# First step's experts chosen and gathered in two halves, second tile's output and row made inside the first four steps, queries in the score banks

## What was changed

- The first h2 row is written in two halves of 512 columns. PE transposes each half as it comes, ACT copies it, and the first query's eight matmuls wait for the half they read.
- DVE reads the first step's scores straight from PSUM in the key search, in place of ACT's copies of them.
- The first step's experts are chosen in two halves: after the best eight pairs are found, `first_indices(0)` makes their indices; the other eight pairs and `first_indices(1)` follow. POOL waits for `idx_ready` once for every eight gathers.
- The output and h2 row of tile 1 (`h2_piece(1, ...)`) move from ahead of the loop into steps 0 to 3. The inverse roots of tiles 1 to 3 are taken together in step 3, and the rows' last piece follows there. The squares on ACT move with them.
- The matmuls of tile 3's output begin at slot 10 of step 0 in place of slot 6, in banks 2 and 3. Queries lie in the score banks 6 and 7, in columns that scores don't use, in place of banks 2 and 3.
- The constants that place DVE's and ACT's code change.

```diff
-FIRST_LATER = 6
+FIRST_LATER = 10
+Y2_BANK = (0, 2, 4, 2)
-DVE_SLOT, ACT_SLOT = 31, 96
+DVE_SLOT, ACT_SLOT = 19, 105
...
+        def query_out(h):
+            return ps[6 + h % 2][:, 2 * NKEYS:2 * NKEYS + P]
...
             with pool.Fori(0, STEPS // 2, 1) as i:
                 for e in range(2):
-                    pool.wait_ge(idx_ready, 2 * i + e + 1)
-                    pool.sem_inc(pool_go, 1)
                     for n in range(TOPK):
+                        if n % EIGHT == 0:
+                            pool.wait_ge(idx_ready, 4 * i + 2 * e + n // EIGHT + 1)
+                            pool.sem_inc(pool_go, 1)
                         pool.wait_ge(slot_free, 2 * TOPK * i + TOPK * e + n + 1)
...
-            pe.wait_ge(h2_ready, 1)
-            transpose_h2(h2[:, 0, :], 0)
+            for b in range(2):
+                pe.wait_ge(h2_ready, b + 1)
+                for k in range(4 * b, 4 * b + 4):
+                    last = nc.tensor.transpose(ps[b][:, (k % 4) * P:(k % 4 + 1) * P],
+                                               h2[:, 0, k * P:(k + 1) * P], ident[:, :])
+                last.then_inc(half_tr if b == 0 else h2_tr, 1)
             pe.wait_ge(v_ready, NJ)
-            for n in range(2):
-                wout2_mm(1, 1, n)
+            wout2_mm(1, 1, 0)
             pe.wait_ge(wq_in, 16)
             pe.wait_ge(keys_in, 16)
-            pe.wait_ge(h2T_ready, 2)
-            query(0, 0)
-            wout2_mm(1, 1, 2)
+            for k in range(KD):
+                if k % 4 == 0:
+                    pe.wait_ge(h2T_ready, k // 4 + 1)
+                last = mm(ps[0][:, 0:P], lhsT=wq[:, k, 0:P], rhs=h2T[:, k, :], start=(k == 0), stop=(k == KD - 1))
+            last.then_inc(q_mm, 1)
+            wout2_mm(1, 1, 1)
...
             pe.wait_ge(q_copied, 2)
+            pe.wait_ge(score_ready, 2)
             score(1)
             for half in range(2):
                 for n in range(1 - half, 8):
                     wout2_mm(2, half, n)
-            pe.wait_ge(y2_read, 2)
...
-                        query(h, 2 + h % 2)
+                        pe.wait_ge(score_ready, 2 * HEADS * t + 2 * h)
+                        query(h, query_out(h))
                     if n == 5:
                         pe.wait_ge(q_copied, HEADS * t + h + 1)
-                        pe.wait_ge(score_ready, 2 * HEADS * t + 2 * (h - 1))
                         score(h)
...
                     if later and k in range(0, 4 * KD, 2):
                         if k == 0:
-                            pe.wait_ge(y2_read, 3)
+                            pe.wait_ge(y2_read, 2)
                         wout2_mm(3, k // 2 // KD, k // 2 % KD)
...
-            copy_h2T(1, 0)
-            copy_q(0, 0, 1)
-            copy_score(0)
-            copy_q(1, 1, 2)
+            for b in range(2):
+                act.wait_ge(*((half_tr, 1), (h2_tr, 1))[b])
+                nc.scalar.copy(h2T[:, 4 * b:4 * b + 4, :],
+                               ps[b][:, :].rearrange("p (k f) -> p k f", k=4)).then_inc(h2T_ready, 1)
+            copy_q(0, ps[0][:, 0:P], 1)
+            copy_q(1, ps[1][:, 0:P], 2)
...
-            root_of_squares(xres[:, 1, :], junk2, NT + 3)
+            late_rows = {(0, 12): 1, (2, 2): 2, (2, 15): 3}
+            late_root = (3, 1)
...
-                stt(hrow, hrow, stats[:, 14:15], ada[:, 3, :], ALU.mult, ALU.add).then_inc(h2_ready, 1)
+                for half in range(2):
+                    c = slice(half * T, (half + 1) * T)
+                    stt(hrow[:, c], hrow[:, c], stats[:, 14:15], ada[:, 3, c], ALU.mult, ALU.add).then_inc(h2_ready, 1)
...
+            def first_indices(half):
+
+                r = slice(EIGHT * half, EIGHT * half + EIGHT)
+                ts(ab[:, r, 0], bpos[:, r], 4, None, ALU.logical_shift_right)
+                ts(ab[:, r, 1], bpos[:, r], TOPK - 1, None, ALU.bitwise_and)
+                dve.drain()
+                nc.vector.tensor_copy(abf[:, r, :], ab[:, r, :])
+                dve.drain()
+                tt(hot[:, r], abf[:, r, :].unsqueeze(3).to_broadcast([P, EIGHT, 2, TOPK]),
+                   iota16[:, :].unsqueeze(1).unsqueeze(1).to_broadcast([P, EIGHT, 2, TOPK]), ALU.is_equal)
+                dve.drain()
+                tt(hot[:, r], hot[:, r], topf[:, :, :].unsqueeze(1).to_broadcast([P, EIGHT, 2, TOPK]), ALU.mult)
+                dve.drain()
+                nc.vector.tensor_reduce(idxf[:, r], hot[:, r].rearrange("p k c a -> p k (c a)"), AX.X, ALU.add)
+                dve.drain()
+                nc.vector.tensor_copy(idx[:, 0, r], idxf[:, r]).then_inc(idx_ready, 1)
...
-            dve.wait_ge(score_ready, 2)
+            dve.wait_ge(score_mm, 1)
             for c in range(2):
                 for piece in range(3):
-                    key_piece(c, piece)
-            for piece in range(5):
-                pair_piece(piece)
-            for piece in range(4):
-                index_piece(piece, 0)
+                    key_piece(c, piece, (score_out(0, 0), score_out(0, 1)))
+            pair_piece(0)
+            pair_piece(1)
+            dve.drain()
+            first_indices(0)
+            pair_piece(2)
+            pair_piece(3)
+            dve.drain()
+            ts(best[:, :], best[:, :], top1[:, 0:1], None, ALU.subtract).then_inc(best_ready, 1)
+            first_indices(1)
             dve.wait_ge(half_tanh, 1)
             gate_piece(0, 0)
             gate_piece(1, 0)
             dve.drain()
-            for piece in range(5):
-                h2_piece(1, piece)
             dve.wait_ge(score_ready, 4)
...
-            late_h2 = {(0, 1): (2, 0), (0, 4): (2, 1), (0, 10): (2, 2), (1, 0): (2, 3), (1, 8): (2, 4),
-                       (2, 9): (3, 0), (2, 11): (3, 1), (2, 14): (3, 2), (3, 1): (3, 3), (3, 8): (3, 4)}
+            late_h2 = {(0, 1): (1, 0), (0, 3): (1, 1), (0, 8): (1, 2), (0, 13): (1, 3),
+                       (1, 8): (2, 0), (1, 10): (2, 1), (1, 13): (2, 2), (2, 0): (2, 3),
+                       (2, 9): (3, 0), (2, 11): (3, 1), (2, 13): (3, 2), (3, 0): (3, 3),
+                       (3, 8): (1, 4), (3, 10): (2, 4), (3, 12): (3, 4)}
```

More of the change, by code:

```diff
@@ L44 @@
 TOPK = 16
+EIGHT = 8
 NKEYS = 128
@@ L276, in mixers_and_peer @@
         vec_go = sem("vec_go")
+        half_tr = sem("half_tr")
         best_ready, half_tanh, idx_ready = map(sem, ("best_ready", "half_tanh", "idx_ready"))
@@ L357, in _ @@
             sp.dma_start(wq.rearrange("p k f -> p (k f)"), w_q).then_inc(wq_in, 16)
-            sp.wait_ge(h2_ready, NT)
+            sp.wait_ge(h2_ready, NT + 1)
             sp.dma_start(fing, row_on_all(final_g)).then_inc(fing_in, 16)
@@ L563, in wout2_mm @@
             def wout2_mm(t, half, n):
-                bank = ps[(0, 2, 4, 4)[t] + half]
+                bank = ps[Y2_BANK[t] + half]
                 k = W_OUT2_ORDER[n]
@@ L597, in transpose_h2, with query @@
                 last.then_inc(h2_tr, 1)
-            def query(h, bank):
+            def query(h, dst):
                 for k in range(KD):
-                    last = mm(ps[bank][:, 0:P], lhsT=wq[:, k, (h % HEADS) * P:(h % HEADS + 1) * P],
+                    last = mm(dst, lhsT=wq[:, k, (h % HEADS) * P:(h % HEADS + 1) * P],
                               rhs=h2T[:, k, :], start=(k == 0), stop=(k == KD - 1))
@@ L626, in _ @@
             score(0)
-            for n in range(3, 6):
+            for n in range(2, 6):
                 wout2_mm(1, 1, n)
@@ L632, in _ @@
                     wout2_mm(1, half, n)
-            query(1, 1)
+            query(1, ps[1][:, 0:P])
             pe.wait_ge(ya_ready, NJ)
@@ L666, in expert_step @@
                         pe.wait_ge(h2n_ready, t + 1)
+                        if later:
+                            pe.wait_ge(y2_read, 4)
                         transpose_h2(h2next, 2)
@@ L852, in copy_h2T, with copy_q @@
                                    ps[bank + b][:, :].rearrange("p (k f) -> p k f", k=4)).then_inc(h2T_ready, 1)
-            def copy_q(h, bank, nth):
+            def copy_q(h, src, nth):
                 act.wait_ge(q_mm, nth)
-                nc.scalar.copy(qT[:, h % 2, :], ps[bank][:, 0:P]).then_inc(q_copied, 1)
+                nc.scalar.copy(qT[:, h % 2, :], src).then_inc(q_copied, 1)
             def copy_score(h):
@@ L881, in _, with act_step @@
             root_of_halves()
-            copy_h2T(1, 0)
-            copy_q(0, 0, 1)
-            copy_score(0)
-            copy_q(1, 1, 2)
+            for b in range(2):
[4 more added lines that the diff above has]
+            copy_q(1, ps[1][:, 0:P], 2)
             act.wait_ge(best_ready, 1)
             nc.scalar.activation(best[:, :], best[:, :], ACT.Tanh, scale=0.5).then_inc(half_tanh, 1)
-            act.wait_ge(idx_ready, 1)
+            act.wait_ge(idx_ready, 2)
             copy_score(1)
-            root_of_squares(xres[:, 1, :], junk2, NT + 3)
-            def act_step(step, parity, switch=None, row=None, late=None):
```

(41 more changed lines are left out.)

## The program it belongs to

```python
y = concat(head_rmsnorm(y_a, gn_a), head_rmsnorm(y_b, gn_b)) @ w_out
x = x + g1 * y
h = modulate(rmsnorm(x, norm2_g), sh2, sc2)          # the h2 rows
x = x + g2 * peer(h, w_q, sub_keys, expert_u, expert_v)
return rmsnorm(x, final_g)

def peer_block(xb):                                   # 128 tokens, 8 heads
    q = (xb @ w_q).reshape(p, 8, 2, 64)
    sc = einsum('phcd,hcnd->phcn', q, sub_keys)       # 2 x 128 scores
    top_s, top_i = top_k(sc, 16)
    cand_s = top_s[:, :, 0, :, None] + top_s[:, :, 1, None, :]    # 16 x 16 pairs
    best_s, best_pos = top_k(cand_s, 16)
    idx = take_along_axis(cand_i, best_pos)           # 16 of 16384 experts
    g = softmax(best_s)
    act = gelu(einsum('phkd,pd->phk', expert_u[idx], xb))
    return einsum('phk,phkd->pd', g * act, expert_v[idx])
```

## Where the time went without the edit

| what | value |
|---|---|
| time, median of 3 runs | 1794.75 us (1794.47 to 1795.33) |
| profiled execution, its own time / its span | 1793.75 us / 1791.9 us |
| granted TensorE clock, mean | 0.992 |
| PE busy / DVE busy | 1574.5 us (88%) / 1497.0 us (84%) |
| ACT busy / POOL busy | 357.0 us (20%) / 812.2 us (45%) |
| chain that ended last | DMA 39%, PE 31%, DVE 14%, issue 7% |
| largest link of that chain | gather `arena<-in_experts,idx`, 39% |
| gathers | 512, median 14.5 us from issue to landing |
| DVE dot products, L1398 | 512, 1.22 us each; idle before them 72.8 us, ended by the gather |

### Profiler output for the unedited kernel

The page is one execution under the profiler, slowest core; times in us unless marked ns, Lnnn a source line. Parts: engine busy times, 40 slices in busy tenths (PEclk is TensorE's granted clock), DMA queues, the critical chain, the costliest instruction groups (busy, mean ns, idle before and its releaser), DMA issues.

```text
span 1791.9 us, 19122 instructions
## 1 busy us (share of the span) xinstructions
PE 1574.5 (88%) x4808; PEld 815.9 (46%) x4808; DVE 1497.0 (84%) x3514; ACT 357.0 (20%) x978; POOL 812.2 (45%) x554
## 2 busy tenths in 40 slices
PE   8999999999989888888888888888888888888887
PEld 6888878777534333333333333333333333333332
DVE  5788877677688988888988888888888888888887
ACT  5223423546111021110101011110011112001101
POOL 2000000000054445665666656556666666566662
PEclk9999999999999999999999999999999999999999
DMA  6565562331299999999999999999999999999997
GB/s 237 195 224 187 199 267 78 136 129 59 94 386 422 421 421 421 421 422 411 419 422 422 421 422 421 422 422 422 422 422 422 422 422 422 423 422 422 422 422 291
DMA packets 92835, 620.72 MB, mean 346 GB/s; under 512 B 11360, under 2 KB 11376, under 8 KB 23408
## 3 DMA queue, kind: packets, MB, share of 16 engines
q0 software_dynamic: 77936, 566.81, 76.7%
q1 hardware_dynamic: 14848, 53.26, 8.1%
HBM read 617.94 MB, written 2.10 MB: 346 GB/s over the span
## 4 chain that ended last, share of the span: by engine, by line
DMA 39%; PE 31%; DVE 14%; issue 7%; DVEq 5%; POOL 3%; ACT 1%; POOLq 0%; ACTq 0%; SPq 0%
DMA arena<-in_experts,idx 39%; PE ps L431 7%; PE ps L432 7%; PE ps L433 7%; PE ps L651 7%; DVE arena L1398 6%; POOL arena L420 3%; DVE arena L1425 2%; PE ps L567 1%; DVEq L1274 1%; DVEq L1314 1%; DVEq L1290 1%; DVE lnw L1292 1%; DMA arena<-in_w_in 1%; DVEq L1331 0%
## 5 line engine op out<-in xcount | busy, mean ns | idle before, releaser
L651 PE MATMUL ps<-arena 128*128 128x512 f32 x2048 | 1003.7, 618 | 199.9 <-DVE arena L1425 195.9
L420 POOL DMA_INDIRECT arena<-in_experts,idx x512 | 788.9, 1541 | 655.2 <-PE ps L651 336.4
L651 PEld LDWEIGHTS ps<-arena 128*128 128x128 f32 x2048 | 356.2, 191 | 798.1 <-DVE arena L1425 528.9
L1398 DVE CUSTOM_DVE_ANT_0 arena<-arena,ada 128x1024 f32<-128x1024 f32 x448 | 548.4, 1224 | 74.9 <-DMA arena<-in_experts,idx 72.8
L898 ACT ACTIVATE lnw<-lnw 128x1 f32<-128x1 f32 x512 | 103.9, 203 | 1122.1 <-DVE lnw L1398 1122.1
L1425 DVE TENSOR_SCALAR arena<-ident,lnw 128x128 f32<-128x128 f32 x512 | 171.1, 334 | 5.7 <-ACT lnw L898 3.8
L384 POOL DMA_DIRECT2D arena<-in_w_ada x24 | 12.7, 530 | 222.4 <-DVE ada L995 218.4
L995 DVE SCALAR_TENSOR_TENSOR ada<-arena,cact,ada 128x512 f32<-128x512 f32 x96 | 72.1, 751 | 16.4 <-DMA arena<-in_w_ada 9.0
L431 PE MATMUL ps<-xT_hl,w_hl 128*128 128x512 f32 x192 | 75.6, 394 | 8.8 <-DVE xT_hl L961 8.8
L956 DVE TENSOR_TENSOR w_hl<-arena,w_hl 128x1024 fp32r<-128x1024 f32 x47 | 57.4, 1221 | 28.4 <-ACT w_hl L687 28.3
L1398 DVE CUSTOM_DVE_ANT_0 arena<-arena 128x1024 f32<-128x1024 f32 x64 | 78.1, 1221 | 2.4 <-DMA arena<-in_experts,idx 1.9
(11 more groups left out here) (233 smaller groups left out, 1652.1 us busy)
## 6 DMA issues: line engine op xcount, KB each, us to landing
arena<-in_w_ada POOLq DMA_DIRECT2D x24, 1024.0 KB, 5.7
arena<-in_w_in SPq DMA_DIRECT2D x44, 512.0 KB, 3.4
arena<-in_experts,idx POOLq DMA_INDIRECT x512, 14.5
arena<-in_w_out SPq DMA_DIRECT2D x14, 512.0 KB, 5.6
lnw<-in_w_in SPq DMA_DIRECT2D x8, 512.0 KB, 4.1
arena<-in_w_grp POOLq DMA_DIRECT2D x4, 1024.0 KB, 10.2
arena<-in_w_out SPq DMA_DIRECT2D x1, 4096.0 KB, 12.7
arena<-in_w_q SPq DMA_DIRECT2D x1, 4096.0 KB, 12.1
```

Source lines behind the costliest of these rows:

```text
L420: nc.gpsimd.indirect_dma_start(slot(n), None, experts, bass.IndirectOffsetOnAxis(ap=idx[:, e, n:n + 1], axis=0)).then_inc(arr[n % RING], 16)
L651: last = mm(ps[half][:, :], lhsT=diag[:, n % RING, :], rhs=slot(n)[:, DM + half * T:DM + (half + 1) * T], start=(e == 0 and n == 0), stop= ...
L1398: nc.vector.tensor_tensor_reduce(out=urow, in0=urow, in1=rows, scale=1.0, scalar=0.0, op0=ALU.mult, op1=ALU.add, accum_out=dots[:, e, n:n ...
```

## On the chip

The kernel needs nearly the same time, 0.24% less.

| | before | after |
|---|---|---|
| time, median of 10 runs each, us | 1795.08 (1794.47 to 1796.54) | 1790.74 (1789.37 to 1791.97) |
| profiled execution, its own time / span, us | 1793.75 / 1791.9 | 1790.01 / 1788.2 |
| granted TensorE clock | 0.992 | 0.995 |
| start of the first gather | 491.88 | 489.20 |
| start of the first dot product | 505.16 | 499.76 |

The ratio of the times is 0.9976, 95% interval 0.9968 to 0.9984: the changed kernel is 4.3 us faster.

What follows compares the result with a forecast made beforehand. Gather transfers were taken to bind the kernel from the first gather on; a first gather 4.6 us earlier plus 1.7 us from the ring gave 6.3 us, 1794.75 to 1788.5 us, range 1786.0 to 1791.3.

Steps and rivals of the forecast that it cites:

- The loop bound by transfers, its end following the first gather: From first gather to end: gather transfers bind at 421 GB/s, 512 gathers take about 1275 us, so the end follows their start.
- The first experts chosen in two halves: Before the first gather: indices made once eight positions stand, about 2.2 us in place of 4.9 from positions to indices.
- The row transposed, copied and queried in halves: Between first h2 row and first key search: stages that ran one after the other overlap, estimated to save 1.4 us.
- the scores read from PSUM without ACT's copies: Before the first key search: DVE reading scores from PSUM drops two copies, saving about 0.5 us.
- The ring of eight slots: Loop start: ninth gather goes out near 503.5 to 504.5, before the first eight end, regaining 1.7 of 2.2 us.
- DVE's extra work in the first four steps: Steps 0 to 3: moved work, at most 5 us of DVE in one step, fits in its 6 us idle.
- The rival: Third and fourth steps outlast transfers by 2 to 3 us each, time about 1796; no own chance, slower overall 0.03.

## Looking back

### Why the prediction was right, and by how much its terms were off

The main cause: the expert loop is bound by its gathers, and the first of them now goes out 3.88 us sooner after the first h2 row is begun (17.99 in place of 21.87 us). DVE's earlier start in the loop adds 1.0 us by keeping the transfers fed. That is 4.9 us from the row to the last dot product (1309.7 to 1304.8), and 4.3 us in the medians (1795.08 to 1790.74). The forecast was 1788.5 us, a gain of 6.3, with a range up to 1791.3, so the median lies 0.6 us inside its slow end: the mechanism held, two of its terms came out smaller.

- The loop bound by transfers, its end following the first gather: right. DVE's waits for gathers in the loop are the same (72.8 and 72.7 us), and from the first gather to the last dot product it is 1287.9 us before and 1286.8 after. With the choice put back in one piece and the loop's code kept where it was, the first gather went out 2.63 us later and the last dot product came 3.3 us later, both counted from the row, and the kernel took 1792.31 us.
- The first experts chosen in two halves, so that about 2.2 us in place of 4.9 lie between the first eight positions and their indices: right. From the first key search to the indices it is 8.44 us in place of 11.00, so 2.56 of the 2.7.
- The row transposed, copied and queried in halves (1.4 us) and the scores read from PSUM without ACT's copies (0.5 us), together 1.9: the first of the two was mis-sized. Together they measured 1.32 (8.47 in place of 9.79 us from the row's product to the key search). The scores from PSUM gave 0.46 of it: from the start of the score matmuls to the key search it is 0.61 us in place of 1.07. The halves gave 0.86: the query began 5.12 us after the row's product in place of 5.98. That term rested on PE taking up the first half while DVE wrote the second. But PE was still in the second tile's output matmuls until 474.6, while the half had stood since about 473.3; all eight transposes ran together behind them, 3.39 us after the product as before. What was gained is that ACT's first copy overlaps the last transposes (both copies were done 0.44 us sooner), and that one product of the second tile's output stands between the transposes and the query in place of two; the query itself began when both copies were done (476.3). With two of those output products moved from ahead of the transposes to behind them, the key search came 0.93 us sooner and the kernel took 1789.78 us.
- The ring of eight slots, refilled before it drains because DVE reaches the loop earlier, 1.7 us: the mechanism was right, the size too large. The ninth gather goes out 16.1 us after the first in place of 20.0, and the slump to 397 GB/s is gone. But only 1.0 us of it is left at the last dot product. With four of the five pieces of tile 1's work put back ahead of the loop, the ninth gather went out at 21.1 us, the rate fell to 365 GB/s between 20 and 40 us, 2.6 us were lost, and the kernel took 1792.03 us. The move is therefore no extra beside the earlier gather, but what lets it keep its gain whole: an earlier gather makes the first eight transfers end earlier too. The 1.0 us is there by the 81st dot product, which follows the first gather by 212.4 us before and 211.2 after; from there to the last it is 1075.5 and 1075.6. Why only 1.0 us of the 2.2 us worth of bytes that the slump had cost is found again in the dot products stays open.
- DVE's extra work in the first four steps is free: right in what came of it, but the room for it was read from a later stretch. The 6 us that DVE has idle are those between 631 and 671 us; between 512 and 551, in the first steps, it had 2.6 us idle of 39 before, and 3.1 of 44 between 507 and 551 after. What shows that the work was free is the rate: from 549 to 669 us, a stretch that holds the third and the fourth step, the changed kernel moved 421 GB/s in each 40 us, as much as a steady step. Its lead over the kernel before shrank from 5.6 us at the 33rd dot product to 3.4 at the 65th and was 3.84 at the 81st; at none of the 512 was it below 2.87. The rival, that heavy slots in those two steps outlast their transfers and give the start back, didn't happen.
- What the sum left out: the stages ahead of the row end at times that scatter. The row's product began between 469.7 and 471.6 us in seven profiled executions, one of each kernel, and at 472.8 in an eighth. In the profiled pair this took 1.2 us off the gain. With the two constants that place DVE's and ACT's code set back to their old values, the kernel took 1790.00 us, not to be told from 1790.74, so no effect of them is shown here.

### What to carry to other kernels

Where a long transfer-bound loop follows a serial start, count the path to its first transfer, and then ask when the ring's first slot comes free: an earlier first transfer keeps its whole gain only if the consumer also reaches the loop earlier. Before an operand is handed over in halves, look at what the engine that receives it is doing when the first half arrives; in-order work queued ahead of it can swallow the overlap. Measure such small terms from the last event that the edit doesn't touch, since the stages ahead ended up to 3 us apart in single executions here. After any edit that changes the number of instructions ahead of a loop, look at the instruction queue's packets before judging the edit.

### What the runs showed of the hardware that was not expected

The place of a loop's code can cost more than anything in this change. With DVE's code 13 instructions earlier and nothing else changed, the kernel took 1881.7 us in place of 1790.7: DVE paused 10.4 to 10.8 us at each of the 13 returns to the top of its two-step loop, and the queue of instruction loads had 88 packets in place of 23, 65 more, which makes five a return. The same happened with the choice in one piece, which has 13 instructions fewer ahead of the loop (1884.1 us), and with the loop moved back by 13 instructions it was gone (1792.3). With DVE's code 12 instructions later and ACT's 9 earlier, by the old constants, there was no pause either (1790.0 us, 23 packets). 91 us over 13 pauses is 7.0 us each, less than a pause. That the gathers already issued hide the rest is argued from one stretch, not tested: around the first pause (740 to 752 us) DVE was busy for 1.3 us of 12 while the transfers ran on at 408 GB/s. While DVE stood, PE idled as well (2.5 us busy of these 12), and the mean granted clock of the whole execution was 0.958 in place of 0.995.

The Trainium skill, page "Runtime: NRT & Kernel Launch", section "Instruction fetch mechanics", says that a taken branch to code outside the pages held on chip has to wait for a fetch of that code. The trace agrees in kind, with pauses and extra instruction packets at the loop's return; the 10.4 us are this case's number.
